# Retention queries and keys projected transposed, outputs from the running state in three passes

**Trace summary.** How to read it: one execution, slowest core, us unless ns; L and a number is a source line. 1 busy time by engine, 2 the same in 40 slices (tenths; PEclk the granted TensorE clock), 3 DMA queues, 4 the chain that set the end, 5 groups by cost and what they waited for, 6 DMA issues and landing times.

```text
span 3188.5 us, 41745 instructions
## 1 busy us (share of the span) xinstructions
PE 3150.1 (99%) x15027; PEld 2514.9 (79%) x15027; DVE 1060.5 (33%) x1895; ACT 994.2 (31%) x1515; POOL 1070.8 (34%) x454
## 2 busy tenths in 40 slices
PE   8999999999999999999999999999999999999998
PEld 7887777777888787777878777787877778888876
DVE  2202254333113524324142432414243351130235
ACT  6523343333233442222213122221312231123344
POOL 6633333232333133332323333232333333333322
PEclk9999999999999999999999999999999999999999
DMA  7433222223223343334344333433433363332243
GB/s 270 143 88 96 74 68 67 68 70 124 80 80 114 122 162 116 114 114 139 121 129 136 113 114 115 141 121 126 139 120 108 108 232 127 101 124 80 79 130 129
DMA packets 212048, 374.53 MB, mean 117 GB/s; under 512 B 20512, under 2 KB 59520, under 8 KB 208832
## 3 DMA queue, kind: packets, MB, share of 16 engines
q1 hardware_dynamic: 138896, 235.44, 23.8%
q10 hardware_dynamic: 72960, 136.48, 13.0%
HBM read 312.68 MB, written 60.16 MB: 117 GB/s over the span
## 4 chain that ended last, share of the span: by engine, by line
issue 73%; POOL 25%; POOLq 1%; DVE 1%; PE 0%; DVEq 0%; ACT 0%
POOL w_lo L639 25%; POOLq L638 0%; POOLq L636 0%; DVE R L2695 0%; DVE R L2705 0%; POOLq L639 0%; PE bank L1208 0%; PE bank L1207 0%; PE bank L1206 0%; DVE stat L2062 0%; DVE stat L2061 0%; DVEq L2055 0%; DVE stat L2064 0%; DVE stat L2060 0%; DVE stat L2063 0%
## 5 line engine op out<-in xcount | busy, mean ns | idle before, releaser
L639 POOL TENSOR_TENSOR w_lo<-w_raw,w_hi 128x1024 fp32r<-128x1024 f32 x440 | 1058.1, 2406 | 2094.2 <-ACT w_hi L1355 2093.7
L669 PE MATMUL bank<-w_hi,xT_hi 128*128 128x512 f32 (+1 forms) x2688 | 1077.3, 401 | 4.0 <-DVE xT_lo L2084 2.5
L671 PE MATMUL bank<-w_hi,xT_lo 128*128 128x512 f32 (+1 forms) x2688 | 1045.6, 389 | 0.0
L670 PE MATMUL bank<-w_lo,xT_hi 128*128 128x512 f32 (+1 forms) x2688 | 1042.8, 388 | 0.0
L1355 ACT ACTIVATE w_hi<-w_raw 128x1024 fp32r<-128x1024 f32 x440 | 466.0, 1060 | 1358.4 <-PE bank L674 1242.0
L669 PEld LDWEIGHTS bank<-w_hi,xT_hi 128*128 128x128 f32 x2688 | 505.9, 188 | 127.7 <-issue 29.3
L671 PEld LDWEIGHTS bank<-w_hi,xT_lo 128*128 128x128 f32 x2688 | 505.2, 188 | 107.5
L670 PEld LDWEIGHTS bank<-w_lo,xT_hi 128*128 128x128 f32 x2688 | 506.6, 188 | 97.1 <-issue 1.9
L673 PE MATMUL bank<-w_hi,xT_sample 128*128 128x512 f32 (+1 forms) x768 | 302.9, 395 | 0.0
L674 PE MATMUL bank<-w_lo,xT_sample 128*128 128x512 f32 (+1 forms) x768 | 297.6, 388 | 0.0
L1367 ACT ACTIVATE R<-bank 128x512 f32<-128x512 f32 (+5 forms) x230 | 115.1, 505 | 343.0 <-PE bank L711 275.4
(11 more groups left out here) (238 smaller groups left out, 2563.1 us busy)
## 6 DMA issues: line engine op xcount, KB each, us to landing
w_raw<-in_w_in_ret SPq DMA_DIRECT2D x128, 512.0 KB, 3.7
w_raw<-in_w_in_even SPq DMA_DIRECT2D x80, 512.0 KB, 3.6
w_raw<-in_w_in_ret SPq DMA_DIRECT2D x128, 256.0 KB, 3.0
R<-in_state_ret ACTq DMA_DIRECT2D x64, 512.0 KB, 5.4
out_ret_state_sample<-R ACTq DMA_DIRECT2D x64, 512.0 KB, 3.4
w_raw<-in_w_out_ret SPq DMA_DIRECT2D x64, 512.0 KB, 3.6
w_raw<-in_w_out_even SPq DMA_DIRECT2D x32, 512.0 KB, 3.6
mix_scratch<-R ACTq DMA_DIRECT2D x16, 576.0 KB, 3.3
```

What stands on the lines that cost most here:

```text
L639: pool.tensor_tensor(wlo[:, s], raw[:, s], whi[:, s].bitcast(F32), ALU.subtract).then_inc(lo_ready, 1)
L669: pe.matmul(acc, th[:, k, tok], hi[:, kk, 0:width], start=first, stop=False)
L670: pe.matmul(acc, th[:, k, tok], lo[:, kk, 0:width], start=False, stop=False)
L671: mm = pe.matmul(acc, tl[:, k, tok], hi[:, kk, 0:width], start=False, stop=last)
```

**Timings so far.**

| quantity | value |
|---|---|
| time, median of 3 runs | 3196.5 us (3195.59 to 3198.38) |
| profiled execution | 3190.24 us, span 3188.5 us |
| TensorE matmul busy | 3150.1 us, 99% |
| VectorE busy | 1060.5 us, 33% |
| ScalarE busy | 994.2 us, 31% |
| GpSimd busy | 1070.8 us, 34% |
| mean granted TensorE clock | 0.998 |

**Reference program.**

```python
D_MODEL = 2048
SEQ = 512
R_HEADS = 8
R_KEY_DIM = 256
R_VAL_DIM = 512
R_CHUNK = 128
...
def retention_chunk(state, q, k, v, log_g):
    t = q.shape[1]
    i = jnp.arange(t, dtype=F32)
    rel = i[:, None] - i[None, :]
    decay = jnp.where(rel[None] >= 0, jnp.exp(jnp.maximum(rel, 0.0)[None] * log_g[:, None, None]), 0.0)
    scores = jnp.einsum('bthd,bshd->bhts', q, k) * decay[None]
    inner = jnp.einsum('bhts,bshe->bthe', scores, v)
    q_decay = jnp.exp((i[:, None] + 1.0) * log_g[None, :])
    cross = jnp.einsum('bthd,bhde->bthe', q * q_decay[None, :, :, None], state)
    k_decay = jnp.exp((t - 1.0 - i)[:, None] * log_g[None, :])
    new_state = jnp.exp(t * log_g)[None, :, None, None] * state + jnp.einsum('bshd,bshe->bhde', k * k_decay[None, :, :, None], v)
    return new_state, inner + cross

def split_ret(z, bsz, t):
    q, k, v, g = jnp.split(z, [R_K_WIDTH, 2 * R_K_WIDTH, 2 * R_K_WIDTH + R_V_WIDTH], axis=-1)
    q = q.reshape(bsz, t, R_HEADS, R_KEY_DIM).astype(F32)
    k = k.reshape(bsz, t, R_HEADS, R_KEY_DIM).astype(F32) * (R_KEY_DIM ** -0.5)
    v = v.reshape(bsz, t, R_HEADS, R_VAL_DIM).astype(F32)
    return q, k, v, g

def ret_output(x, o, g, w_out):
    bsz, t = x.shape[0], x.shape[1]
    on = standardize(o).reshape(bsz, t, R_V_WIDTH)
    return x + (jax.nn.silu(g.astype(F32)) * on).astype(x.dtype) @ w_out

def odd_layer_prompt(x, g_mix, w_in, w_out):
    bsz, seq, _ = x.shape
    q, k, v, g = split_ret(rmsnorm(x, g_mix) @ w_in, bsz, seq)
    log_g = retention_log_decay()
    nc = seq // R_CHUNK

    def to_chunks(a):
        return a.reshape(bsz, nc, R_CHUNK, a.shape[2], a.shape[3]).swapaxes(0, 1)

    def step(state, qkv):
        qc, kc, vc = qkv
        return retention_chunk(state, qc, kc, vc, log_g)

    state0 = jnp.zeros((bsz, R_HEADS, R_KEY_DIM, R_VAL_DIM), F32)
    state, o = lax.scan(step, state0, (to_chunks(q), to_chunks(k), to_chunks(v)))
    o = o.swapaxes(0, 1).reshape(bsz, seq, R_HEADS, R_VAL_DIM)
    return ret_output(x, o, g, w_out), state.astype(x.dtype)
```

**Change tried.** Queries and keys of the prompt are projected with the weights as the stationary operand (`gemm_heads`), so they come out transposed, and ScalarE copies them unscaled into `qkT`. T then only transposes the keys back, 2 transposes for a chunk in place of 4, and is issued two steps later; the tokens' norm scale moves into the scores, the decayed keys and the group norm. The output of a chunk reads the running state in three rounded matmuls for each half in place of one f32 matmul. For that VectorE splits each half of the state into `state_hi` and `state_lo` at each update but the last, and after the second half the next chunk's queries into `q_hi` and `q_lo`; the new semaphore `split_state` tells TensorE.

```diff
 def window_points(stage):
     return sorted(E_POINTS + {"pair2": MIXES, "pair3z": EARLY_Z}.get(stage, []))
 
-RB_POINTS = [(2 + 4 * c, f"T{c}") for c in range(NT)] + [(5 + 4 * c, f"ST{c}") for c in range(NT)] + [(18, "T4"), (22, "ST4")]
+RB_POINTS = [(4 + 4 * c, f"T{c}") for c in range(NT)] + [(5 + 4 * c, f"ST{c}") for c in range(NT)] + [(18, "T4"), (22, "ST4")]
 W_STEPS = (3, 8, 10, 12, 26, 28, 30, 36)
 RC_POINTS = [(2, "OI")] + [(4 + 9 * c, f"O{c}") for c in range(NT)] + \
     [(5 + 9 * c, f"U{c}0") for c in range(NT)] + [(7 + 9 * c, f"U{c}1") for c in range(NT)] + \
...
         S_hi = R2r[:, at:at + NT * P].rearrange("p (t n) -> p t n", n=P)
         c = Carve(R2r, at + 5 * P + 2 * RV + 8 * RV + 2 * DEC_B * HB + 4 * RK)
         kdec_lo = c.take(2, RK)
+        c = Carve(R2r, c.at - 2 * RK - 4 * RK)
+        q_hi, q_lo = c.take(2, P), c.take(2, P)
+        state_hi = R2r[:, 5 * D:5 * D + 2 * RV].rearrange("p (m n) -> p m n", n=RV)
+        state_lo = R1r[:, 0:4 * CW].rearrange("p (m a n) -> p m a n", m=2, n=CW)
 
         kzb = split[:, 0:2 * RK].rearrange("p (s n) -> p s n", s=2)
         Vx = split[:, 2 * RK:].rearrange("p (g n) -> p g n", g=2)
...
                         elif g == groups - 1:
                             mm.then_inc(full[t], 1)
 
-            def gemm_heads(L, stage, between):
+            def gemm_heads(L, stage, between, tag="acc", i=0):
 
                 for g in range(GPC):
                     slot = g % RING
                     for n in ALL:
                         between(PT * g + n)
                         if g == 0:
-                            pe.wait_ge(*is_free(stage, ("acc", n)))
+                            pe.wait_ge(*is_free(stage, (tag, n), i))
                         head = slice(n * P, (n + 1) * P)
                         for kk in range(GK):
                             k = GK * g + kk
...
                 column_step("n1", from_x0, 3, 3, FOURTH, step)
                 first_use("n1", step)
 
-            gemm(Lin(base), "retA", "acc", between=ret_first)
+            gemm_heads(Lin(base), "retA", ret_first)
 
             def retention_step(stage, h, i, name):
                 kind = name[0]
...
                 if kind == "T":
                     c = int(name[1])
                     r = rows(c)
-                    if c == NT:
-                        wait_apart()
+                    if c < NT:
+                        for n in range(2):
+                            mm = tp(bk[:, n * P:(n + 1) * P], qkT[:, 2 + n, c * P:(c + 1) * P])
+                        mm.then_inc(FULL(stage, name), 1)
+                        return
+                    wait_apart()
                     for n in range(4):
                         mm = tp(bk[:, n * r:(n + 1) * r], QK[0:r, c, n * P:(n + 1) * P], r)
                 elif kind == "S":
                     c = int(name[2])
                     r = rows(c)
-                    pe.wait_ge(*is_drained(stage, f"T{c}", i))
+                    if c == NT:
+                        pe.wait_ge(*is_drained(stage, f"T{c}", i))
                     for k in range(2):
                         mm = pe.matmul(bk[0:r, 0:r], qkT[:, 2 + k, c * P:c * P + r], qkT[:, k, c * P:c * P + r],
                                        start=(k == 0), stop=(k == 1))
...
                     pe.matmul(bk[:, :], S_hi[:, c], V_lo[:, c], start=False, stop=False)
                     mm = pe.matmul(bk[:, :], S_lo[:, c], V_hi[:, c], start=False, stop=(c == 0))
                     if c:
-                        pe.wait_ge(*is_drained(stage, f"U{c - 1}1", i))
+                        pe.wait_ge(split_state, 3 * h + c)
                         for k in range(2):
-                            mm = pe.matmul(bk[:, :], qkT[:, k, c * P:(c + 1) * P], rstate[:, k], start=False, stop=(k == 1))
+                            low, out = state_lo[:, k, :, 0:RK], bk[:, :].rearrange("p (a n) -> p a n", n=RK)
+                            pe.matmul(bk[:, :], q_hi[:, k], state_hi[:, k], start=False, stop=False)
+                            pe.matmul(out, q_hi[:, k], low, start=False, stop=False)
+                            mm = pe.matmul(bk[:, :], q_lo[:, k], state_hi[:, k], start=False, stop=(k == 1))
                 elif kind == "U":
                     c, m = int(name[1]), int(name[2])
                     pe.wait_ge(kdec_ready, 4 * h + (c + 1))
...
 
                 gemm(Lin(base + GPC, 3 * GPC, h), "ret", "B", h, between=lambda step: retention_steps(RB_POINTS, "ret", h, h, step))
                 gemm(Lin(base + 2 * GPC, 3 * GPC, h), "ret", "C", h, between=lambda step: retention_steps(RC_POINTS, "ret", h, h, step))
-                gemm(Lin(base + 3 * GPC, 3 * GPC, h), "ret", "A", h, between=lambda step: retention_steps(RA_POINTS, "ret", h, h, step))
+                gemm_heads(Lin(base + 3 * GPC, 3 * GPC, h), "ret", lambda step: retention_steps(RA_POINTS, "ret", h, h, step), "A", h)
             h = RH - 1
             L = base + GPC + 3 * GPC * h
             gemm(Lin(L), "retZ", "B", between=lambda step: retention_steps(RB_POINTS, "retZ", h, 0, step))
...
                 for t in range(NT):
                     act.wait_ge(*is_full(stage, (("A" if stage != "retA" else "acc"), t), i))
                     bk = bank_of(stage, (("A" if stage != "retA" else "acc"), t))
-                    copy(QK[:, t], bk[:, :], scale=scale_of(t)).then_inc(FREE(stage, (("A" if stage != "retA" else "acc"), t)), 1)
+                    copy(qkT[:, t, 0:SEQ], bk[:, :]).then_inc(FREE(stage, (("A" if stage != "retA" else "acc"), t)), 1)
 
             def v_evac(stage, i):
                 for t in range(NT):
...
                     r = rows(c)
                     act.wait_ge(*is_full(stage, name, i))
                     bk = bank_of(stage, name)
-                    copy(qkT[:, :, c * P:c * P + r], bk[:, 0:4 * r].rearrange("p (a n) -> p a n", n=r)).then_inc(FREE(stage, name), 1)
+                    if c < NT:
+                        copy(QK[:, c, RK:2 * RK], bk[:, 0:RK]).then_inc(FREE(stage, name), 1)
+                    else:
+                        copy(qkT[:, :, SEQ:SEQ + NS], bk[:, 0:4 * r].rearrange("p (a n) -> p a n", n=r)).then_inc(FREE(stage, name), 1)
 
             def gates_step(stage, h, i, name):
                 if name[0] == "O" and name[1] != "I":
...
 
             columns("n1", 3, "norm_mix1")
             rms_scales(plan.st["n1"], 47, 5)
+            do(v.tensor_tensor(stat[:, 28:32], stat[:, 90:94], stat[:, 90:94], ALU.mult))
             v.wait_ge(x_saved, 80)
             v.wait_ge(zm_in, 16)
             base = plan.groups["ret"]
...
                     bk = bank_of(stage, name)
                     dec = rdec[:, 0:P] if c < NT else rdec[0:NS, P:P + NS]
                     if c < NT:
-                        do(v.tensor_tensor(score, bk[:, 0:P], dec, ALU.mult))
+                        do(v.scalar_tensor_tensor(score, bk[:, 0:P], scale_of(c), dec, ALU.mult, ALU.mult))
                         do(v.tensor_scalar(S_hi[:, c], score, 1.0, None, ALU.mult))
                         do(v.tensor_tensor(S_lo[:, c], score, S_hi[:, c].bitcast(F32), ALU.subtract).then_inc(FREE(stage, name), 1))
                     else:
...
                             ins = v.tensor_tensor(qz[:, k, 4 * g:4 * g + 4], q, zm[:, 0:4, 0:HB], ALU.mult)
                     do(ins.then_inc(qz_ready, 1))
 
-            def decayed_keys(h, c):
-                keys, scale = QK[:, c, RK:2 * RK], kd[:, bass.ds(h, 1)]
+            def decayed_keys(stage, i, c):
+                v.wait_ge(*is_drained(stage, f"T{c}", i))
+                keys, scale = QK[:, c, RK:2 * RK], stat[:, 24 + c:25 + c]
                 do(v.tensor_scalar(kdec[:, c % 2], keys, scale, None, ALU.mult))
                 do(v.scalar_tensor_tensor(kdec_lo[:, c % 2], keys, scale, kdec[:, c % 2].bitcast(F32), ALU.mult, ALU.subtract).then_inc(kdec_ready, 1))
 
...
             def group_vars(h):
 
                 own, sam = bass.ds(h, 1), bass.ds(h + RH, 1)
-                do(v.tensor_scalar(stat[:, 51:55], stat[:, 65:73:2], qd2[:, own], EPS, ALU.mult, ALU.add))
+                do(v.tensor_tensor(stat[:, 51:55], stat[:, 65:73:2], stat[:, 28:32], ALU.mult))
+                do(v.tensor_scalar(stat[:, 51:55], stat[:, 51:55], qd2[:, own], EPS, ALU.mult, ALU.add))
                 do(v.tensor_scalar(stat[0:NS, 55:56], stat[0:NS, 73:74], qd2[0:NS, sam], EPS, ALU.mult, ALU.add).then_inc(var_ready, 1))
 
             def group_norm(h):
                 own, sam = bass.ds(h, 1), bass.ds(h + RH, 1)
                 v.wait_ge(std_ready, plan.st["gn"] + 1 + h)
                 newton(stat[:, 80:85], stat[:, 51:56], stat[:, 74:79], stat[:, 56:61])
-                do(v.tensor_scalar(stat[:, 80:84], stat[:, 80:84], qd[:, own], None, ALU.mult))
+                do(v.scalar_tensor_tensor(stat[:, 80:84], stat[:, 80:84], qd[:, own], stat[:, 90:94], ALU.mult, ALU.mult))
```

(16 more changed lines are left out.)

**Estimate beforehand.** TensorE, busy for 99% of the span, was taken to bound the kernel. 3196.5 us less 14.4 of saved work plus 26 of new waits gave 3208 us, range 3190 to 3222, slower with 0.67.

**Effect.** Run time went up by 0.89%.

The change makes the kernel slower: 3225.28 us (median of 4 runs, 3217.47 to 3225.88) against 3196.05 us, a ratio of 1.0089 with a 95% interval of 1.0075 to 1.0102, or about 29 us more. The profiled execution took 3225.88 us, with a span of 3224.1 us.

What follows compares the result with a forecast made beforehand.

Steps and rivals of the forecast that it cites:

- The term of the waits: TensorE in the retention heads: 2.2 us plus perhaps 1.1 us of new waiting per head, times 8, 26 us added.
- The gains: TensorE's shorter state reads (0.35 us each, 24 times, 8.4 us) and fewer transposes (about 0.19 us, 32 times, 6 us).
- The exchanged operands of the projection: Projection of queries and keys on TensorE: as many 512-column matmuls as before, so nothing was counted.
- The first wait: After U01, VectorE's splits (some 2.2 us) stand before the next W drain; TensorE stands about 2.2 us per head.
- the lump of 1.1 us per head: Perhaps 1.1 us more per head of TensorE waiting, behind U21 and where GpSimd's weight splits stretch VectorE's copies.

**Why the prediction was right in kind and wrong in size.**

The prediction forecast 3208 us: 14.4 us less work on TensorE against 26 us of new waits. The kernel took 3225.28 us. The sign was right, and so was the mechanism: VectorE, working in order, delays the drains that TensorE needs. The term of the waits was sized at little more than half.

Names used below: U01 is the second half of the prompt's state update behind the first chunk, U00 the first half, U21 the second half behind the third chunk. W10 and W11 are the two halves of one sample's state update, one matmul each; W40 and W41 are those of another sample. All of them write PSUM bank 7, and each is issued when VectorE has emptied the bank (the drain).

**Main cause.** VectorE splits the state and the queries into a rounded and a rest part, and these operations stand in its list ahead of the drains of bank 7 that TensorE needs next. With these splits left out and all of TensorE's new passes kept, the kernel took 3178.0 us, and with them 3225.4 us on the same chip: they cost 47 us. VectorE is busy for 36% of the span, so it is not a lack of time overall: with the same operations, three of a head's six splits moved behind later drains, the kernel took 3200.9 us, 6.0 more than the kernel before on that chip, where the change was 29.6 slower on its own. About 24 us, half of the loss, came back by order alone.

**The gains were sized right.** 8.4 us were forecast for the state reads and 6 us for the transposes. In the trace a read fell by 0.34 to 0.35 us, 24 times 8.2 us; the stretch from a chunk's transposes to the start of the third matmul behind them fell from 0.89 to 0.68 us, 32 times 6.7 us. The sum, 14.9 us, is near the forecast; without the splits the kernel was 17.8 us faster than before (ratio interval 0.9931 to 0.9965). Five waits ahead of transposes, 2.2 us in all, that stood in the trace before are not in the trace after, where the transposes are issued two steps later; the prediction did not count them. The exchanged operands of the projection cost nothing that shows, as was assumed: with the projection and the transposes alone changed the kernel took 3184.0 us against 3195.8. From there to the kernel with the new reads but no splits, at 3178.0, is 5.9 us, where the trace has 8.2 for the reads.

**The first wait was sized right.** Forecast: the W matmul two behind U01 (W11) waits 2.2 us per head, because the splits stand before the W drain. Measured: the distance of W11 from W10 grew from 1.62 to 3.99 us, by 2.37, times 8 is 19.0 us. The operations that the forecast added up took 0.43 and 0.69 us for the state half and 0.79 for the queries, for which it had 0.43, 0.75 and 0.9; no line of the trace was read for the queries.

**The step that failed is the lump of 1.1 us per head, 8.8 us in all, for everything else.** It was to cover the wait behind U21 and the stretching of VectorE's copies by GpSimd, and no line of the trace was read for it: no operation was followed in time against GpSimd's, and U00's split, which stands ahead of U01's copy, was not in the sum. The runs showed three things in its place, about 25 us.

- The wait behind U21 (W40 to W41) grew by 0.85 us per head, 6.8 us. There the copy half of U21's split meets GpSimd's weight split and takes 1.99 us in place of 0.43 (2.21 in the last head).
- U00's split meets GpSimd's weight split in every head: one of its two operations takes 2.5 to 2.7 us in place of 0.43 or 0.69. In seven of eight heads it is the copy into the rounded half, in the first the subtraction of it. So U01's copy is late, and W10, for which no wait was forecast, came 1.2 to 1.7 us later than before, 13.1 us in all. With U00's split read from PSUM the two operations took 0.69 us each while GpSimd was running, that wait vanished and the kernel took 3215.1 us.
- In four of the eight heads the granted clock fell to half for 3.4 us behind the waits of W10 and W11, which the sum did not have at all. The way from W11 to the third W matmul behind it, 4.78 us in a head without such a stretch, took 6.07 to 6.32: 1.3 to 1.5 us more, 5.5 us in all.

The three waits together are 38.9 us (19.0, 6.8 and 13.1), and with the clock about 44: close to the 47 that the run without splits gave back. The forecast had 26. Less the 14.9 us of gains, 29.5 us remain, beside 29.2 measured; with what stayed open below, so close a match is partly luck.

**What stayed open.** Stretches at half clock also lie outside the heads, not at the same places from one execution to the next. The timed executions of the kernel before spread over 3189.7 to 3198.4 us, at a mean granted clock of 0.996 to 0.998 where it was noted; the profiled one took 3190.24. Differences of some 5 us between medians are therefore not assigned to a part.

**How it could have been seen beforehand.** In the trace before the change the batch keys (a masking of a sample's keys, 128x256, 0.35 us) already took 1.67 to 1.88 us in one place of every head, and 0.54 us in the mean. In one head, VectorE and then GpSimd's weight split:

```profile
1264.99 1.87 DVE L2567 TENSOR_SCALAR ret_split<-R,cst 128x256 fp32r<-128x256 f32 x1
```

```profile
1264.31 2.39 POOL L639 TENSOR_TENSOR w_lo<-w_raw,w_hi 128x1024 fp32r<-128x1024 f32 x1 [6.70 <-ACT w_hi L1355]
```

VectorE's operations on SBUF alone were being stretched in just this stage. An added operation of this kind has two durations, and the list behind it has to be walked with the longer one wherever GpSimd runs.

**What to carry to other kernels.**

An engine that works in order delays everything behind an added operation, whatever its share of busy time: list what it does between two uses of the bank that the bounding engine waits for, and compare the sum with the distance of those uses. Put work whose result is needed late behind the drains that are needed soon; here that alone gave back about 24 us of 47, and the rest did not come back: the drains of other W matmuls were delayed in turn, at the price of 15.4 us of new waits. Reading a split's source from PSUM rather than from its copy in SBUF kept it clear of GpSimd here and brought the kernel from 3225.4 to 3215.1 us; the bank was held for 1.5 us longer.

**What the runs showed of the hardware.**

Operations of VectorE on SBUF alone that were stretched ended 0.15 to 0.55 us behind GpSimd's subtraction: a subtraction of 0.69 us took 2.73, a copy of 0.43 us up to 2.67, batch keys of 0.35 us 2.30. A copy that began at the very moment of GpSimd's (1259.31 and 1259.30) took its 0.43 us, and GpSimd 2.69 in place of 2.41. With PSUM as the source, copy and subtraction took 0.69 us in the middle of GpSimd's work, in all eight heads. The Trainium skill, page "SBUF — State Buffer", section "Who interferes with whom", says that VectorE and GpSimd share a pair of ports under an exclusive lock held for a whole instruction, needed by VectorE for two SBUF inputs (against a GpSimd instruction that reads SBUF) or in its two-port modes, and that one SBUF input outside these modes does not contend. The trace agrees for the subtraction, which has two SBUF inputs, and for the operations that read PSUM. The copies and the batch keys have one; that a copy of this size takes 0.43 us from SBUF and 0.69 from PSUM fits a faster mode, but no run here shows which mode they were in.

The granted clock fell behind waits that were each short. TensorE with the change, in a head where it fell (lines of its timeline, then its stretches: length, busy us and counts, then the granted clock, PEclk, the third figure from the end):

```profile
1641.89 0.49 PE L1250 MATMUL bank<-ret_split 128*128 128x512 f32 x1 [1.56 <-DVE R L2626]
...
1645.89 0.51 PE L1250 MATMUL bank<-ret_split 128*128 128x512 f32 x1 [2.11 <-DVE R L2644]
...
1648.75 0.63 PE L676 MATMUL bank<-w_hi,xT_lo 128*128 128x512 f32 x1
1649.17 0.63 PE L674 MATMUL bank<-w_hi,xT_hi 128*128 128x512 f32 x1
```

```profile
1647.60:1651.00 3.40, 3.40 (x10) 2.66 (x10) 1.20 (x3) 1.06 (x1) 1.37 (x1) 0.58 0.80 244
1651.00:1654.40 3.40, 3.40 (x17) 2.75 (x16) 1.81 (x3) 0.00 (x0) 1.01 (x1) 1.00 0.64 181
```

After waits of 1.56 and 2.11 us with work between them, ten matmuls fit into a stretch that holds seventeen at full clock; they start 0.42 us apart in place of 0.23. The level is 1.2 GHz, half of 2.4. Three of the other four heads had the same pair of waits, and the fourth 1.35 and 2.10 us, and no such stretch followed. With U00's split read from PSUM only the second wait was left, 1.97 to 2.12 us, and a stretch at half clock followed it in seven of eight heads; what sets the two kinds of heads apart is not shown. Without the splits, and with the splits moved later, no half clock lay in the heads at all.
